# Turning the q and k projections: weights stationary, turned activations moving

## The chip, the core and the metric

The kernel runs on one core of one Trainium2 chip. The metric is the device time of one execution in microseconds; the kernel before took 894.64 us (median of 3 runs, 893.44 to 894.86). "PE" is TensorE, whose weight loads have a row of their own (PEld); DVE is VectorE, ACT is ScalarE, POOL is GpSimd, SP issues the DMAs.

## The reference, cut to what matters

Two layers on 256 positions of width 2048: a differential attention layer and a Conformer convolution layer, each on an RMS-normed input, then a last RMS norm. All is float32. The change lies in the attention layer:

```
xn = x * rsqrt(mean(x*x) + eps) * gain
q, k, v, gate = split(xn @ w_in)          # w_in 2048 x 8192, 8 heads, q and k 2 x 128 wide per head
q = q * 128**-0.5
s = q @ k.T + bias                        # per head two score maps of 256 x 256
p = softmax(s);  a = p[0] - lam * p[1];  o = a @ v      # v 256 wide per head
x = x + (rmsnorm(o) * head_gain * (1 - lambda_init) * silu(gate)) @ w_out
```

The convolution layer (a projection to 6144 columns, 31 taps, a layer norm, a projection back) is not touched.

## The kernel before

**Float32 by three products.** Each factor of a large product is split into a high part of type float32r (ACT copies it) and a low part, the rest (DVE or POOL subtracts). A product is then three matmuls, high by high, high by low and low by high, all added up in the same PSUM columns.

**Chunks.** A weight chunk is 512 input features (4 tiles `k` of 128) by 512 output columns. SP loads it, ACT makes `w_hi` (`high_part`, L422), DVE makes `w_lo` (`low_part`, L717; POOL does it in the late part of the kernel), and PE multiplies. Four buffers stand in a ring, so the parts of chunk i+4 are made while PE works on chunk i+1 to i+3. A group of 512 output columns takes four chunks. `project` (L1051) holds 128 positions of the turned activations as the stationary operand and moves 512 weight columns: 4 tiles by 2 position tiles by 3 products, 24 matmuls a chunk, each into one of two PSUM banks of `acc`. There are four such banks; groups use two of them in turn.

**A pair of heads.** The attention layer runs over 4 pairs of heads. A pair is 16 slots, one chunk each: slots 0 to 3 are q, 4 to 7 k, 8 to 11 v, 12 to 15 the gate. Each engine has a `pair_slot(j, i)` that says what it does in slot i beside its part of the ring. Pair 0 stands alone, pairs 1 and 2 are a loop, pair 3 stands alone.

**How q and k get turned.** For the scores q and k are wanted with the head's features on the partitions. `project` leaves positions on the partitions. So ACT empties q into `qk_rows` with the norm factor `rstd_q` of the position as its scale (slot 3, `empty_acc`, L490), PE turns the rows in 8 transposes of 128 by 128 after slot 5 (L1023), ACT writes `q_hi` from there (L484) and DVE `q_lo` (L770). The same happens to k in slots 7 and 9, with `rstd`. PE makes the scores after slots 10 and 11 (L1102 to L1104, 12 matmuls of 256 columns each time), DVE adds the bias (L791) and takes the maximum, ACT takes the exponential, DVE combines the two maps (slot 12, L815 and L817), PE turns the result after slot 13 and multiplies by v after slot 14 (L1125 to L1127).

**The norm factor.** The first projection starts before the norm factor is known, since the factor is applied afterwards. ACT squares the rows of x as they land (L474), takes a root (L480), DVE makes `rstd` (L739) and `rstd_q` (L765). In the kernel before only ACT's emptying of q waits for it.

**Order of the work.** The order on each engine is written out by hand, and semaphores join the engines: `w_free` counts chunks that PE is done with, `acc_free` emptied banks of `acc`, `a_full`/`a_free` and `d_full`/`d_free` the banks `a` and `d`.

Of the kernel before, what the change touches and what calls it, by code (L numbers as in the profile page):

```python
# [26 lines left out]
P = 128  # L27
SEQ = 256
# [47 lines left out]
def build(nc, x, x_turned, vectors, taps, final_gain, rel_bias, attn_w_in, attn_w_out, conv_w_in,  # L76
          conv_w_out, conv_b_out, onehot, out):
    with ExitStack() as ctx:  # L78
# [44 lines left out]
        with ExitStack() as one:  # L123
# [8 lines left out]
            with ExitStack() as two:  # L132
                m_rows = sb("m_rows", [P, ST, D], F32, two)
                qk_rows = sb("qk_rows", [P, ST, GW], F32, two)
# [4 lines left out]
                probs = sb("probs", [P, 4, 2, SEQ], F32, two)  # L139

                a_parts = [q[:].rearrange("p (h k) s -> p h k s", h=2) for q in q_parts]
                o_rows = qk_rows
# [51 lines left out]
        part_hi = sem("part_hi")  # L194
        max_ready, exp_done, a_ready = sem("max_ready"), sem("exp_done"), sem("a_ready")
# [37 lines left out]
        A_START, A_PER_PAIR = 2, 8  # L233
# [184 lines left out]
        def _(act):  # L418
# [73 lines left out]

            def pair_slot(j, i):
# [26 lines left out]
                if i == 5:  # L520
                    for f in range(2):
                        high_of_a(A + f, f, q_parts[0][:, 2 * f:2 * f + 2].rearrange("p a s -> p (a s)"))
                if i == 7:
                    empty_acc(G + 1, 1, qk_rows, ACT.Copy, rstd)
                if i == 9:
                    for f in range(2):
                        high_of_a(A + 2 + f, f, k_parts[0][:, 2 * f:2 * f + 2].rearrange("p a s -> p (a s)"))
                if i == 13:
                    for h in range(2):
                        high_of_a(A + 4 + h, h, a_parts[0][:, h].rearrange("p k s -> p (k s)"))  # L530
                if i == 14:
                    for st in range(ST):
                        empty_a(A + 6 + st, st, o_rows[:, st])
                    act.wait_ge(a_free, 2 + A + 8)
# [171 lines left out]
        def _(dve):  # L706
# [58 lines left out]
            dve.tensor_scalar(rstd_q, rstd, float(HD) ** -0.5, None, ALU.mult).then_inc(rstd_ready, 1)  # L765

            def low_of_a(j, n, par, parts):

                dve.wait_ge(part_hi, 8 * j + n + 1)
                dve.tensor_tensor(parts[1], bank_a[par][:], parts[0].bitcast(F32), ALU.subtract).then_inc(a_free, 1)  # L770

            def pair_slot(j, i):
                if i in (5, 9):
                    for f in range(2):
                        low_of_a(j, f + (0 if i == 5 else 2), f,
# [485 lines left out]
```

## Time and profile before

| | |
|---|---|
| time of the 3 runs | 893.44, 894.64, 894.86 us |
| profiled execution, first to last instruction (span) | 890.2 us; its time with what lies around the span is not recorded apart |
| PE busy | 871.8 us, 98% |
| PE weight loads busy | 708.1 us, 80% |
| DVE, ACT, POOL busy | 577.1 (65%), 452.1 (51%), 262.7 us (30%) |
| matmuls | 3968, each with a weight load of its own |
| mean granted clock of TensorE | 0.995 |
| DMA | 163.54 MB, mean 184 GB/s |

In the groups of instructions and in the time line below, a matmul's own duration overlaps that of the next (0.40 us for one, though the next starts 0.23 us later), since its end is modelled. What a matmul costs is therefore read from start to start.

### The profile page before, as it was taken

To read this page: it belongs to the slowest core of one execution; us is meant where nothing else is said; L and a number is where in the kernel's file an instruction comes from. 1 tells how busy PE (TensorE), PEld (TensorE's weight loads), DVE (VectorE), ACT (ScalarE), POOL (GpSimd) and SP (SyncE) were. 2 spreads that over 40 slices of the span, in tenths; PEclk is the share of its full clock that TensorE was granted. 3 is DMA by queue.
4 is the path that set the end of the run, shared out by engine and by line. 5 is a ranking of instruction groups with operands and counts; after the bars stand their busy time and mean duration, and the time that the engine had idled before them with its cause. 6 is when DMAs were issued, how large, how long until landed. Compare 5 with 4: busy or idle time off the path is not lost.

```text
span 890.2 us, 10496 instructions
## 1 busy us (share of the span) xinstructions
PE 871.8 (98%) x3968; PEld 708.1 (80%) x3968; DVE 577.1 (65%) x888; ACT 452.1 (51%) x583; POOL 262.7 (30%) x70
## 2 busy tenths in 40 slices
PE   8999999999999999999999999999999999988996
PEld 7788888888888888888888888888888888866875
DVE  6457544574448544576445536989988899495693
ACT  7746543546445633556444544544454455665532
POOL 0000000000000000000000017777777777647890
PEclk9999999999999999999999999999999999999998
DMA  9976566565664566544555455555555555436522
GB/s 325 395 257 216 160 208 179 181 172 177 188 185 136 159 198 189 181 150 142 190 188 185 146 189 187 173 167 183 189 172 163 185 189 186 146 103 237 191 83 95
DMA packets 97267, 163.54 MB, mean 184 GB/s; under 512 B 3232, under 2 KB 38304, under 8 KB 96712
## 3 DMA queue, kind: packets, MB, share of 16 engines
q1 hardware_dynamic: 96032, 161.29, 55.6%
q10 hardware_dynamic: 1192, 1.67, 0.5%
q8 instruction: 28, 0.46, 0.2%
q14 instruction: 15, 0.12, 0.0%
HBM read 160.83 MB, written 3.69 MB: 185 GB/s over the span
## 4 chain that ended last, share of the span: by engine, by line
issue 76%; POOL 20%; PE 2%; POOLq 1%; ACT 0%; DVE 0%; ACTq 0%
POOL sb_w_lo L413 20%; POOLq L78 1%; PE ps_acc L1060 1%; PE ps_acc L1062 1%; PE ps_acc L1061 1%; POOLq L412 0%; POOLq L410 0%; ACT sb_junk L685 0%; ACT sb_xs L701 0%; DVE sb_xs L1004 0%; ACTq L78 0%; POOLq L413 0%; POOL sb_ident L402 0%; POOL sb_uT L408 0%; ACT sb_small L697 0%
## 5 line engine op out<-in xcount | busy, mean ns | idle before, releaser
L422 ACT ACTIVATE sb_w_hi<-sb_w_raw 128x2048 fp32r<-128x2048 f32 x141 | 269.5, 1914 | 254.1 <-PE ps_acc L1062 244.8
L717 DVE TENSOR_TENSOR sb_w_lo<-sb_w_raw,sb_w_hi 128x2048 fp32r<-128x2048 f32 x85 | 194.7, 2291 | 155.6 <-ACT sb_w_hi L422 155.4
L413 POOL TENSOR_TENSOR sb_w_lo<-sb_w_raw,sb_w_hi 128x2048 fp32r<-128x2048 f32 x56 | 261.2, 4671 | 107.7 <-ACT sb_w_hi L422 107.7
L1060 PE MATMUL ps_acc<-sb_w_hi,sb_act_hi 128*128 128x512 f32 x640 | 254.4, 397 | 2.1 <-DVE sb_w_lo L753 2.1
L1062 PE MATMUL ps_acc<-sb_w_hi,sb_act_lo 128*128 128x512 f32 x640 | 252.6, 395 | 0.0
L1061 PE MATMUL ps_acc<-sb_w_lo,sb_act_hi 128*128 128x512 f32 x640 | 252.6, 395 | 0.0
L1060 PE MATMUL ps_acc<-sb_w_hi,sb_conv_hi 128*128 128x512 f32 x512 | 206.0, 402 | 6.9 <-DVE sb_conv_lo L960 5.8
L1062 PE MATMUL ps_acc<-sb_w_hi,sb_conv_lo 128*128 128x512 f32 x512 | 203.1, 397 | 0.0
L1061 PE MATMUL ps_acc<-sb_w_lo,sb_conv_hi 128*128 128x512 f32 x512 | 203.1, 397 | 0.0
L897 DVE SCALAR_TENSOR_TENSOR ps_d<-sb_uT,sb_dwT,ps_d 128x256 f32<-128x256 f32 x480 | 190.0, 485 | 0.0
L407 POOL MEMSET sb_uT<- 128x240 f32 x1 | 0.3, 307 | 497.1 <-PE ps_acc L1062 497.1
L1060 PEld LDWEIGHTS ps_acc<-sb_w_hi,sb_act_hi 128*128 128x128 f32 x640 | 120.0, 188 | 31.3 <-DVE sb_w_lo L753 2.4
L1062 PEld LDWEIGHTS ps_acc<-sb_w_hi,sb_act_lo 128*128 128x128 f32 x640 | 119.9, 187 | 29.4
L1061 PEld LDWEIGHTS ps_acc<-sb_w_lo,sb_act_hi 128*128 128x128 f32 x640 | 120.1, 188 | 27.9
L1060 PEld LDWEIGHTS ps_acc<-sb_w_hi,sb_conv_hi 128*128 128x128 f32 x512 | 96.7, 189 | 30.2 <-DVE sb_conv_lo L960 6.6
L1062 PEld LDWEIGHTS ps_acc<-sb_w_hi,sb_conv_lo 128*128 128x128 f32 x512 | 96.7, 189 | 23.3
L1061 PEld LDWEIGHTS ps_acc<-sb_w_lo,sb_conv_hi 128*128 128x128 f32 x512 | 96.7, 189 | 21.7
L911 DVE SCALAR_TENSOR_TENSOR sb_uT<-ps_a,sb_vec_all,sb_uT 128x256 f32<-128x256 f32 x16 | 7.8, 485 | 30.3 <-ACT sb_uT L286 30.1
L982 DVE TENSOR_TENSOR sb_xs<-sb_xs,sb_b_out_bc 128x512 f32<-128x512 f32 x8 | 18.9, 2402 | 8.4 <-DMA sb_gain_bc<-in_final_gain 8.4
L490 ACT ACTIVATE sb_qk_rows<-ps_acc,sb_small 128x512 f32<-128x512 f32 x16 | 10.1, 683 | 25.8 <-PE ps_acc L1062 25.4
L484 ACT ACTIVATE sb_q_hi<-ps_a 128x512 fp32r<-128x512 f32 x16 | 8.7, 595 | 28.1 <-PE ps_a L1023 28.1
L995 DVE TENSOR_TENSOR sb_xs<-sb_xs,sb_gain_bc 128x512 f32<-128x512 f32 x6 | 18.4, 3098 | 2.9 <-ACT sb_junk L685 2.9
(142 smaller groups left out, 531.5 us busy)
## 6 DMA issues: line engine op xcount, KB each, us to landing
sb_w_raw<-in_attn_w_in SPq DMA_DIRECT2D x61, 1024.0 KB, 5.4
sb_w_raw<-in_conv_w_in SPq DMA_DIRECT2D x64, 512.0 KB, 4.5
sb_w_raw<-in_attn_w_out SPq DMA_DIRECT2D x16, 1024.0 KB, 5.0
sb_w_raw<-in_conv_w_in SPq DMA_DIRECT2D x16, 1024.0 KB, 5.2
sb_w_raw<-in_conv_w_out SPq DMA_DIRECT2D x16, 1024.0 KB, 5.2
sb_w_raw<-in_attn_w_in SPq DMA_DIRECT2D x6, 512.0 KB, 8.7
sb_xT<-in_x_turned SPq DMA_DIRECT2D x4, 512.0 KB, 8.7
sb_xs<-in_x SPq DMA_DIRECT2D x2, 1024.0 KB, 15.8
```

The lines of the kernel that those rows point to most:

```text
L78: with ExitStack() as ctx:
L413: pool.tensor_tensor(w_lo[slot][:], w_raw[slot][:], w_hi[slot][:].bitcast(F32), ALU.subtract).then_inc(lo_ready_pool, 1)
L422: act.activation(w_hi[slot][:], w_raw[slot][:], ACT.Copy).then_inc(hi_ready, 1)
L484: act.activation(dst, bank_a[par][:], ACT.Copy).then_inc(part_hi, 1)
L490: act.activation(dst[:, st], acc[:, 2 * par + st], func, scale=scale[:, st:st + 1]).then_inc(acc_free, 1)
L717: dve.tensor_tensor(w_lo[slot][:], w_raw[slot][:], w_hi[slot][:].bitcast(F32), ALU.subtract).then_inc(lo_ready, 1)
L897: dve.scalar_tensor_tensor(out_, src, dwT[:, k, tap:tap + 1], out_, ALU.mult, ALU.add).then_inc(tap_done, 1)
L982: dve.tensor_tensor(cols, cols, b_out_bc[:, n * GW:(n + 1) * GW], ALU.add).then_inc(y_ready_pre, 1)
L995: dve.tensor_tensor(cols, cols, gain_bc[:, n * GW:(n + 1) * GW], ALU.mult).then_inc(gained, 1)
L1060: pe.matmul(into, left_hi, w_hi[i][:, k], start=(kt == 0), stop=False)
L1061: pe.matmul(into, left_hi, w_lo[i][:, k], start=False, stop=False)
L1062: ins = pe.matmul(into, left_lo, w_hi[i][:, k], start=False, stop=(kt == KT - 1))
```

## The change

PE's `project_turned` takes the place of `project` in slots 0 to 7: a 128-column piece of the weights is stationary, and the 256 turned activations move. So q and k come out with features on the partitions, and the rows, their emptying and their transposes go. The norm factor of a position now varies along the columns: for q it is applied where the bias is added (DVE, `scalar_tensor_tensor` with `rstd_q` per query position), for k DVE multiplies by `rstd_bc`, a tile that has the factors of all 256 positions on every partition. PE makes that tile once, after slot 4 of pair 0 (`spread_rstd`: ones by a diagonal matrix of the factors), and ACT copies it from PSUM. `q_hi` and `q_lo` are read straight from `acc`; `k_hi` and `k_lo` from `k_scaled`, which lies in `probs`. `o_rows` gets the memory of `qk_rows`.

```diff
-        A_START, A_PER_PAIR = 2, 8
+        A_START, A_PER_PAIR = 3, 4
...
 ScalarE
+            def high_of_q(j):
+                act.wait_ge(w_free, RING + NCH * (4 * j + 1))
+                for f in range(2):
+                    act.activation(q_parts[0][:, 2 * f:2 * f + 2].rearrange("p a s -> p (a s)"), acc[:, f], ACT.Copy
+                                   ).then_inc(q_hi_ready, 1)
...
                 if i == 3:
-                    act.wait_ge(rstd_ready, 2)
-                    act.wait_ge(m_ready, 4 * (j + 1))
-                    empty_acc(G, 0, qk_rows, ACT.Copy, rstd_q)
+                    high_of_q(j)
...
-                if i == 5:
+                if i == 8:
                     for f in range(2):
-                        high_of_a(A + f, f, q_parts[0][:, 2 * f:2 * f + 2].rearrange("p a s -> p (a s)"))
-                if i == 7:
-                    empty_acc(G + 1, 1, qk_rows, ACT.Copy, rstd)
-                if i == 9:
-                    for f in range(2):
-                        high_of_a(A + 2 + f, f, k_parts[0][:, 2 * f:2 * f + 2].rearrange("p a s -> p (a s)"))
+                        act.wait_ge(k_ready, 2 * j + f + 1)
+                        act.activation(k_parts[0][:, 2 * f:2 * f + 2].rearrange("p a s -> p (a s)"), k_scaled[:, f],
+                                       ACT.Copy).then_inc(k_hi_ready, 1)
...
-            act.wait_ge(rstd_ready, 2)
-            empty_acc(0, 0, qk_rows, ACT.Copy, rstd_q)
+            high_of_q(0)
             high_part(RING + 3, 3, 2)
+            act.wait_ge(a_full, 3)
+            act.activation(rstd_bc, bank_a[0][:, 0:SEQ], ACT.Copy).then_inc(a_free, 1)
+            act.wait_ge(a_free, 2 + 3)
...
 VectorE
             dve.tensor_scalar(rstd_q, rstd, float(HD) ** -0.5, None, ALU.mult).then_inc(rstd_ready, 1)
+            dve.wait_ge(consts_ready, 3)
+            for st in range(ST):
+                dve.tensor_scalar(rstd_diag[:, st * P:(st + 1) * P], ident[:], rstd[:, st:st + 1], None, ALU.mult
+                                  ).then_inc(rstd_diag_ready, 1)
+            dve.wait_ge(rstd_ready, 2)
...
+                if i == 3:
+                    for f in range(2):
+                        dve.wait_ge(q_hi_ready, 2 * j + f + 1)
+                        hi, lo = [part[:, 2 * f:2 * f + 2].rearrange("p a s -> p (a s)") for part in q_parts]
+                        dve.tensor_tensor(lo, acc[:, f], hi.bitcast(F32), ALU.subtract).then_inc(acc_free, 1)
+                if i == 7:
+                    if type(j) is int and j == 0:
+                        dve.wait_ge(a_free, 2 + 3)
+                    dve.wait_ge(w_free, RING + NCH * (4 * j + 2))
+                    for f in range(2):
+                        spread = rstd_bc.unsqueeze(1).to_broadcast([P, 2, SEQ])
+                        dve.tensor_tensor(k_scaled[:, f].rearrange("p (a s) -> p a s", a=2),
+                                          acc[:, 2 + f].rearrange("p (a s) -> p a s", a=2), spread, ALU.mult
+                                          ).then_inc(k_ready, 1)
+                if i == 8:
+                    for f in range(2):
+                        dve.wait_ge(k_hi_ready, 2 * j + f + 1)
+                        hi, lo = [part[:, 2 * f:2 * f + 2].rearrange("p a s -> p (a s)") for part in k_parts]
+                        dve.tensor_tensor(lo, k_scaled[:, f], hi.bitcast(F32), ALU.subtract).then_inc(acc_free, 1)
...
-                        dve.tensor_tensor(probs[:, hq], bank_d[hq % 2][:].rearrange("p (c s) -> p c s", c=2),
-                                          window, ALU.add).then_inc(d_free, 1)
+                        dve.scalar_tensor_tensor(probs[:, hq], bank_d[hq % 2][:].rearrange("p (c s) -> p c s", c=2),
+                                                 rstd_q[:, qt:qt + 1], window, ALU.mult, ALU.add).then_inc(d_free, 1)
...
 TensorE
+            def project_turned(i, par, hi, lo, halfway=None):
+                for k in range(CK):
+                    if k == CK // 2 and halfway:
+                        halfway()
+                    kt = i * CK + k
+                    for f in range(GW // P):
+                        into = acc[:, 2 * par + f // 2, (f % 2) * SEQ:(f % 2 + 1) * SEQ]
+                        left_hi, left_lo = w_hi[i][:, k, f * P:(f + 1) * P], w_lo[i][:, k, f * P:(f + 1) * P]
+                        pe.matmul(into, left_hi, hi[:, kt], start=(kt == 0 and f % 2 == 0), stop=False,
+                                  skip_group_check=True)
+                        pe.matmul(into, left_hi, lo[:, kt], start=False, stop=False, skip_group_check=True)
+                        ins = pe.matmul(into, left_lo, hi[:, kt], start=False, stop=(kt == KT - 1),
+                                        skip_group_check=True)
+                ins.then_inc(w_free, 1)
+
+            def spread_rstd():
+                free_a(2)
+                pe.wait_ge(rstd_diag_ready, 2)
+                pe.matmul(bank_a[0][:, 0:SEQ], ones[:], rstd_diag, start=True, stop=True).then_inc(a_full, 1)
...
-                project(i % NCH, t % 2, act_hi, act_lo, (lambda: second_half(i)) if head else None)
-                if i in (5, 9):
-
-                    pe.wait_ge(acc_free, 4 + 2 * (4 * j + (i - 1) // 4))
-                    for f in range(2):
-                        n = A + (0 if i == 5 else 2) + f
-                        free_a(n)
-                        for c in range(2):
-                            for st in range(ST):
-                                ins = turn(bank_a[f][:, c * SEQ + st * P:c * SEQ + (st + 1) * P],
-                                           qk_rows[:, st, (2 * f + c) * HD:(2 * f + c + 1) * HD])
-                        ins.then_inc(a_full, 1)
+                halfway = (lambda: second_half(i)) if head else None
+                if t < 2:
+                    project_turned(i % NCH, t % 2, act_hi, act_lo, halfway)
+                else:
+                    project(i % NCH, t % 2, act_hi, act_lo, halfway)
                 if i in (10, 11):
                     if i == 10:
-                        pe.wait_ge(a_free, 2 + A + 4)
+                        pe.wait_ge(acc_free, 4 + 2 * (4 * j + 2))
...
                 if i == 2:
                     sums_and_line()
+                if i == 4:
+                    spread_rstd()
```

## Rows read from the trace of the kernel before

**Rows 1.** Page: busy us, share of the span, instructions, of each engine.
```profile
PE 871.8 (98%) x3968; PEld 708.1 (80%) x3968; DVE 577.1 (65%) x888; ACT 452.1 (51%) x583; POOL 262.7 (30%) x70
```
**Rows 2.** Stretches: us; PE, PEld, DVE, ACT, POOL busy; PE clock; DMA share; GB/s.
```profile
112.00:210.00 98.00, 98.00 (x458) 80.17 (x457) 52.98 (x53) 49.06 (x61) 0.00 (x0) 1.00 0.58 176
...
775.00:812.00 37.00, 31.25 (x130) 24.35 (x129) 31.97 (x32) 26.07 (x38) 19.61 (x5) 0.95 0.27 86
```
**Rows 3.** Groups of PE: names, shapes, count | busy us, mean ns | idle us before, releasers.
```profile
L1060 PE MATMUL ps_acc<-sb_w_hi,sb_act_hi 128*128 128x512 f32 x640 | 254.4, 397 | 2.1 <-DVE sb_w_lo L753 2.1
...
L1060 PEld LDWEIGHTS ps_acc<-sb_w_hi,sb_act_hi 128*128 128x128 f32 x640 | 120.0, 188 | 31.3 <-DVE sb_w_lo L753 2.4 <-issue 0.9
...
L1023 PE MATMUL ps_a<-sb_ident,sb_qk_rows 128*128 128x128 f32 x64 | 8.3, 272 | 0.0
...
L1125 PEld LDWEIGHTS ps_a<-sb_v_hi,sb_q_hi 128*128 128x128 f32 x32 | 6.1, 191 | 0.2
```
**Rows 4.** Time line of PE, pair 0, slots 8 to 10: start us, us, instruction.
```profile
59.93 0.39 PE L1060 MATMUL ps_acc<-sb_w_hi,sb_act_hi 128*128 128x512 f32 x1
...
67.40 0.40 PE L1062 MATMUL ps_acc<-sb_w_hi,sb_act_lo 128*128 128x512 f32 x1
67.64 1.03 PE L1023 MATMUL ps_a<-sb_ident,sb_qk_rows 128*128 128x128 f32 x8
68.43 0.48 PE L1060 MATMUL ps_acc<-sb_w_hi,sb_act_hi 128*128 128x512 f32 x1
68.75 0.39 PE L1061 MATMUL ps_acc<-sb_w_lo,sb_act_hi 128*128 128x512 f32 x1
```
**Rows 5.** Time line of PE, pair 0, after slot 14: the product with v.
```profile
100.26 0.28 PE L1125 MATMUL ps_a<-sb_v_hi,sb_q_hi 128*128 128x256 f32 x1
...
100.72 0.28 PE L1126 MATMUL ps_a<-sb_v_lo,sb_q_hi 128*128 128x256 f32 x1
...
103.12 0.40 PE L1060 MATMUL ps_acc<-sb_w_hi,sb_act_hi 128*128 128x512 f32 x1
```
**Rows 6.** Time line of the head, three engines: the norm factor, and slot 5's start.
```profile
36.05 1.93 ACT L474 ACTIVATE sb_probs<-sb_xs 128x2048 f32<-128x2048 f32 x1 [0.60 <-DMA sb_xs<-in_x]
...
38.75 0.40 PE L1060 MATMUL ps_acc<-sb_w_hi,sb_act_hi 128*128 128x512 f32 x1
...
40.07 0.17 DVE L765 TENSOR_SCALAR sb_small<-sb_small 128x2 f32<-128x2 f32 x1
...
40.37 0.79 ACTq L518 DMA_DIRECT2D window_scratch<-line_scratch  x1
```
**Rows 7.** Time line, layer norm: diagonals on DVE, then their spreading on PE.
```profile
770.89 0.48 DVE L903 TENSOR_SCALAR sb_diag<-sb_ident,sb_ln_stat 128x128 f32<-128x128 f32 x2
...
773.29 1.03 PE L1189 MATMUL ps_d<-sb_diag,sb_ones 128*128 128x256 f32 x4
...
773.97 0.58 PE L1060 MATMUL ps_acc<-sb_w_hi,sb_conv_hi 128*128 128x512 f32 x1
...
774.38 0.40 PE L1061 MATMUL ps_acc<-sb_w_lo,sb_conv_hi 128*128 128x512 f32 x1
```
**Rows 8.** Time line of pair 0: three hand-overs to PE, maker and user.
```profile
56.63 1.26 ACT L490 ACTIVATE sb_qk_rows<-ps_acc,sb_small 128x512 f32<-128x512 f32 x2 [3.29 <-PE ps_acc L1062]
...
74.11 0.28 PE L1102 MATMUL ps_d<-sb_k_hi,sb_q_hi 128*128 128x256 f32 x1
...
66.10 2.29 DVE L717 TENSOR_TENSOR sb_w_lo<-sb_w_raw,sb_w_hi 128x2048 fp32r<-128x2048 f32 x1 [4.08 <-ACT sb_w_hi L422]
...
82.57 0.40 PE L1060 MATMUL ps_acc<-sb_w_hi,sb_act_hi 128*128 128x512 f32 x1
...
92.05 0.48 DVE L817 SCALAR_TENSOR_TENSOR sb_probs<-sb_probs,sb_small 128x256 f32<-128x256 f32 x1
...
93.78 1.03 PE L1023 MATMUL ps_a<-sb_ident,sb_probs 128*128 128x128 f32 x8
```
**Rows 9.** Groups of DVE and ACT, columns as in rows 3.
```profile
L791 DVE TENSOR_TENSOR sb_probs<-ps_d,sb_bias_w 128x512 f32<-128x512 f32 x16 | 11.0, 689 | 12.8 <-PE ps_d L1104 12.8
...
L801 DVE SCALAR_TENSOR_TENSOR sb_v_lo<-ps_acc,sb_small,sb_v_hi 128x512 fp32r<-128x512 f32 x8 | 5.6, 745 | 0.0
```

More of the change, by code:

```diff
@@ L133, in build @@
                 m_rows = sb("m_rows", [P, ST, D], F32, two)
-                qk_rows = sb("qk_rows", [P, ST, GW], F32, two)
+                o_rows = sb("o_rows", [P, ST, GW], F32, two)
+                rstd_bc = m_rows[:, ST - 1, D - SEQ:D]
+                rstd_diag = o_rows[:, 0, 0:SEQ]
                 q_parts = [sb(f"q_{part}", [P, 4, SEQ], F32R, two) for part in ("hi", "lo")]
@@ L139, in build @@
                 probs = sb("probs", [P, 4, 2, SEQ], F32, two)
+                k_scaled = probs[:, 0:2].rearrange("p a c s -> p a (c s)")
                 a_parts = [q[:].rearrange("p (h k) s -> p h k s", h=2) for q in q_parts]
-                o_rows = qk_rows
                 bias_w = sb("bias_w", [P, 2, BW], F32, two)
@@ L194, in build @@
         part_hi = sem("part_hi")
+        q_hi_ready, q_lo_ready, k_hi_ready, k_lo_ready, k_ready = (
+            sem("q_hi_ready"), sem("q_lo_ready"), sem("k_hi_ready"), sem("k_lo_ready"), sem("k_ready"))
+        rstd_diag_ready = sem("rstd_diag_ready")
         max_ready, exp_done, a_ready = sem("max_ready"), sem("exp_done"), sem("a_ready")
@@ L770, in low_of_a @@
                 dve.tensor_tensor(parts[1], bank_a[par][:], parts[0].bitcast(F32), ALU.subtract).then_inc(a_free, 1)
             def pair_slot(j, i):
-                if i in (5, 9):
+                if i == 3:
                     for f in range(2):
-                        low_of_a(j, f + (0 if i == 5 else 2), f,
-                                 [part[:, 2 * f:2 * f + 2].rearrange("p a s -> p (a s)")
-                                  for part in (q_parts if i == 5 else k_parts)])
+                        dve.wait_ge(q_hi_ready, 2 * j + f + 1)
+                        hi, lo = [part[:, 2 * f:2 * f + 2].rearrange("p a s -> p (a s)") for part in q_parts]
+                        dve.tensor_tensor(lo, acc[:, f], hi.bitcast(F32), ALU.subtract).then_inc(acc_free, 1)
@@ L778, in pair_slot @@
+                if i == 8:
[3 more added lines that the diff above has]
+                        dve.tensor_tensor(lo, k_scaled[:, f], hi.bitcast(F32), ALU.subtract).then_inc(acc_free, 1)
                 if i == 13:
                     for h in range(2):
-                        low_of_a(j, 6 + h, h, [part[:, h].rearrange("p k s -> p (k s)") for part in a_parts])
+                        low_of_a(j, 2 + h, h, [part[:, h].rearrange("p k s -> p (k s)") for part in a_parts])
@@ L1116, in pair_slot @@
                     pe.wait_ge(acc_free, 4 + 2 * (4 * j + 3))
-                    pe.wait_ge(a_free, 2 + A + 6)
+                    pe.wait_ge(a_free, 2 + A + 2)
                     for qt in range(ST):
-                        free_a(A + 6 + qt)
+                        free_a(A + 2 + qt)
                         for h in range(2):
```

14 lines of the change are left out of this document (7 added, 7 removed).

## The prediction

> **What bounds the kernel now.** I read the page's busy times first: PE is busy 98% of the span [rows 1]. A busy PE need not be a full one, so next came the stretches: over a whole pair of heads PE is busy 98.00 of 98.00 us at granted clock 1.00, while DVE and ACT work about half of it [rows 2]. Then the groups of PE: 640 matmuls of the attention layer's first product had 2.1 us of idle time ahead of them, all at the very start [rows 3]. So in the attention layer each nanosecond that PE gains or loses in its own stream moves the end, as long as nobody is late for PE. Later stages follow PE in order and shift with it; only between 775 and 812 us does PE idle (31.25 busy of 37) [rows 2], and that part waits for the layer norm, which starts from work that shifts as a whole.
>
> The third thing to read is the time line from start to start. 32 matmuls of 512 columns lie between 59.93 and 67.40: 7.47/32 = 0.2334 us each [rows 4]. 256 columns are seen in the product with v: 20 of them from 100.72 to 103.12, 0.1200 us each, while the first four of the block (100.26 to 100.72) take 0.115 [rows 5]. Half the columns do not take half the time.
>
> **The change part by part, on PE.**
>
> Transposes go. In rows 4 eight transposes start at 67.64, the next matmul at 68.43, and that one takes 0.32 instead of 0.2334 to its successor. Cost of a block: 0.79 + 0.09 = 0.88 us. The group has 64 transposes [rows 3], thus 8 blocks: 8 x 0.876 = **-7.0 us** (unrounded starts). No other work hides them: PE was never idle there.
>
> Narrow matmuls come. q and k are 8 slots of 24 matmuls in 4 pairs, 768 matmuls of 512 columns; each becomes two of 256. At 0.1200 that is 2 x 0.1200 - 0.2334 = 0.0066 us each, x 768 = **+5.1 us**. This is the term to doubt, since 1 ns on the pace is 1536 x 0.001 = 1.5 us. Bounds from near rows: the whole block with v (100.26 to 103.12, 24 matmuls, 0.1192) gives +3.8; 0.121 gives +6.6. Far ones: the block's first four (0.115) would give -2.6; transposes at 0.79/8 = 0.099 are shorter still; loads that did not overlap (0.191 each [rows 3]) would give 768 x (0.382 - 0.2334) = +114. I take 0.1200: same shape, same triple of products into the same columns, same change of stationary operand, and the pace is flat from the fifth matmul to the last.
>
> The spreading of the norm factor comes, in two parts. First the matmul: in the layer norm two such products are 4 records from 773.29 to 773.97, and the matmul behind them takes 0.41 to its successor (774.38) instead of 0.23 [rows 7]. One product is half of the records: about 0.24 plus 0.18, **+0.4 us** (bounds 0.3 and 0.9, the latter being the cost of both).
>
> Second, a new wait, on PE itself. PE stands in slot order, so at the end of slot 4 of pair 0 it waits for `rstd_diag_ready`, and everything behind it waits too. Slot 5 began at 38.75 [rows 6]; five slots of narrow matmuls push that by 5 x 24 x 0.0066 = 0.8 to 39.55. The factor comes from x's second half: landing (36.05, where ACT waited 0.60 for the DMA), squares, root, reciprocal, `rstd_q` at 40.07 + 0.17 [rows 6]. Nothing of that chain runs through PE, so it does not move. Two diagonals take 0.48 on DVE [rows 7]: ready at about 40.73. PE waits 40.73 - 39.55 = **+1.2 us**, and this is not regained, since PE is full afterwards. Bounds: 0.6 if x lands before ACT wants it, 2.2 if it lands 1 us later. With the old code only ACT waited for the factor, with no one late behind it.
>
> Sum on PE: -7.0 + 5.1 + 0.4 + 1.2 = **-0.3 us**.
>
> **The other engines, costed at nothing.** DVE adds two multiplications per pair (PSUM and a repeated operand, as the bias addition: 0.69 each [rows 9]) and turns four additions into a form with one more factor (0.689 to 0.745 [rows 9], +0.06 each); ACT loses four copies per pair (1.26 for two [rows 8]). What could become late:
> - k for the scores. Before, ACT emptied k from 56.63 on; now DVE multiplies then (1.4 us), makes the low part of a chunk (2.3), ACT copies (1.2), DVE subtracts (1.3 or so): done some 6 us after 56.6, and the first score matmul stood at 74.11 [rows 8]. 11 us of cover.
> - The tightest hand-over I found: the last combination of the maps ends at 92.05 + 0.48 = 92.53, PE turns it from 93.78 [rows 8], 1.25 us of cover. The dearer addition stands twice in that chain: 0.11. If both additions doubled (+1.4) the cover would be gone and 0.1 us lost per pair.
> - ACT now copies `rstd_bc` after a weight chunk's high part, then issues the window DMA: it stood at 40.37 [rows 6] and goes to about 43.5. SP waits for that DMA before the loads of slot 12 on, so DVE's `w_lo` of slot 12 moves from 66.10 to about 69; PE wants it at 82.57 [rows 8]. Covered.
>
> The span would go from 890.2 to 889.9. The time of the profiled execution itself is not given apart; the three runs lie 3.2 to 4.7 us above its span, and I leave that as it is: 894.64 - 0.3 = **894.3 us**.
>
> A rule of the Trainium skill against the row: "TensorE: Matmul & The Clock Gate", section "Back-to-back issue gap", has back-to-back matmuls cost their columns at 2.4 GHz and about 2.5 ns on top, 215.8 ns for 512 columns and 109.2 for 256. By the page the narrow form would cost 768 x 2.6 ns = 2.0 us (an estimate), and the time would be 891.2 us. The trace disagrees with both of its figures (233.4 and 120.0).
>
> **Rivals.**
>
> A, slower: the long stream of narrow matmuls is paced by its weight loads. Place: slots 0 to 7 of each pair, 384 narrow matmuls in a row, where the trace before has at most 24. For it: with 512 columns the load side had 31.3 us of idle over 640 loads, in the block with v 0.2 us over 32 [rows 3], so the loads have no slack left and the fast start of the block is used up after four. Against: the pace is then flat at 0.1200. A load took 188 ns in the wide stream and 191 in the block with v [rows 3]; if loads set the pace, one more such step of 1.6% makes 0.1219 and +2.9 us: **897.2 us**. It decides for slower from a pace of 0.1214 on (2.1 us over my sum). "Perfetto Trace Analysis" in the Trainium skill, section "Identifying the Most-Contended Engine", would judge how full TensorE is by its useful work and the busy share of its weight loads; the trace agrees that the loads are what has least room here.
>
> B, faster: no stall in the head (x lands sooner or ACT gets to it sooner) and the pace of the whole block with v, 0.1192: -0.3 - 1.2 - 1.3 = -2.8, **891.8 us**. For it: each chunk may begin with some loads in hand. Against: the 0.60 wait for x in rows 6 is only half of the stall.
>
> C, the late idle stretch falls otherwise. Between 775 and 812 us PE idled 5.75 us and the granted clock averaged 0.95 [rows 2]: 5% of 37 us is missing, so for some 3.7 us TensorE ran at 1.2 instead of 2.4 GHz, right after a long idle time, and lost half of them, 1.8 us. After a shift this may be absent or come twice: **892.5 or 896.1 us**. The runs of before already spread by 1.4 us.
>
> D, much faster: the pace of the block's first four, 0.115 [rows 5], holds throughout, because loads run ahead of the matmuls: -7.0 - 2.6 + 0.4 + 1.2 = -8.0, **886.6 us**. Against it: that lead is gone from the fifth matmul on, in the one block of 24 shown.
>
> **How the numbers follow.** What a measurement of this kernel can tell from no change is about 0.2%, 1.8 us: faster is below 892.85, slower above 896.43. Chances: the sum as worked out 0.57 (its own range 892.9 to 896.4); A 0.18; B 0.12; D 0.03; C 0.10, half each way. Faster: 0.12 + 0.03 + 0.05 = 0.20. Slower: 0.18. Same: 0.57 + 0.05 = 0.62. The range 891.7 to 897.3 takes in B, C and the nearer half of A; it leaves out D and the far half, 0.12.
>
> **What would show it.** In the profile after: no transposes of `qk_rows`; narrow matmuls start 0.120 us apart, from slot to slot 5.76 instead of 5.60 us; a pair takes 98.0 - 1.75 + 1.28 = 97.5 us; PE idles once, about 1.2 us, near 39.6 us, released by DVE's diagonals. I would be wrong if the pace lies outside 0.119 to 0.1214, if PE idles anywhere else in the attention layer, or if the stall is over 3 us.

## The result and the profile after

The kernel after took 888.87 us (median of 4 runs, 888.79 to 889.78), the kernel before beside it 894.06 (4 runs, 893.44 to 894.86): ratio 0.9947, 95% interval 0.9935 to 0.9959. The 55 executions of before on record fall into three groups: 6 at 892.0 to 892.2 us, 29 at 893.3 to 893.8 and 20 at 894.6 to 895.1. So after is 5.2 us faster where the forecast was 0.3, and lies below the range's low end of 891.7. The prediction was wrong. The profiled execution of after took 888.85 us with a span of 886.9, so 2.0 us lie around a span.

The page's busy times of after, which answer to [rows 1], and the groups of PE and its weight loads (columns as in [rows 3]):

```profile
PE 868.8 (98%) x4674; PEld 739.7 (83%) x4674; DVE 581.0 (66%) x898; ACT 443.9 (50%) x568; POOL 262.6 (30%) x70
```
```profile
L1105 PE MATMUL ps_acc<-sb_act_hi,sb_w_hi 128*128 128x256 f32 x512 | 144.3, 282 | 2.3 <-DVE sb_w_lo L763 2.3
...
L1108 PEld LDWEIGHTS ps_acc<-sb_act_hi,sb_w_lo 128*128 128x128 f32 x512 | 97.0, 189 | 0.0
L1105 PEld LDWEIGHTS ps_acc<-sb_act_hi,sb_w_hi 128*128 128x128 f32 x512 | 96.8, 189 | 3.5 <-DVE sb_w_lo L763 2.5 <-issue 0.9
L1107 PEld LDWEIGHTS ps_acc<-sb_act_lo,sb_w_hi 128*128 128x128 f32 x512 | 96.7, 189 | 0.2
```

The 1536 narrow matmuls are there, and in their stream the load side has almost no idle time left (0.0 and 0.2 us, and 3.5 at starts), as rival A said. But the pace is another one than A's. In the time line of PE these are the first matmuls of two neighbouring slots of pair 1, 48 matmuls apart, and then the first of pairs 1 and 2, in after and in the first profile of before:

```profile
120.41 0.28 PE L1105 MATMUL ps_acc<-sb_act_hi,sb_w_hi 128*128 128x256 f32 x1
126.07 0.28 PE L1105 MATMUL ps_acc<-sb_act_hi,sb_w_hi 128*128 128x256 f32 x1
```
```profile
109.10 0.28 PE L1105 MATMUL ps_acc<-sb_act_hi,sb_w_hi 128*128 128x256 f32 x1
...
205.75 0.28 PE L1105 MATMUL ps_acc<-sb_act_hi,sb_w_hi 128*128 128x256 f32 x1
```
```profile
108.73 0.39 PE L1060 MATMUL ps_acc<-sb_w_hi,sb_act_hi 128*128 128x512 f32 x1
...
206.71 0.39 PE L1060 MATMUL ps_acc<-sb_w_hi,sb_act_hi 128*128 128x512 f32 x1
```

A slot takes 5.66 us instead of the predicted 5.76: 117.8 ns a matmul as the mean over the stream. A pair takes 96.65 us instead of the predicted 97.5; in before it took 97.98. The end of slot 4 in pair 0, three engines:

```profile
39.52 0.17 DVE L775 TENSOR_SCALAR sb_small<-sb_small 128x2 f32<-128x2 f32 x1
...
39.60 0.47 DVE L778 TENSOR_SCALAR sb_o_rows<-sb_ident,sb_small 128x128 f32<-128x128 f32 x2
39.66 0.28 PE L1108 MATMUL ps_acc<-sb_act_hi,sb_w_lo 128*128 128x256 f32 x1
...
40.22 0.67 PE L1116 MATMUL ps_a<-sb_o_rows,sb_ones 128*128 128x256 f32 x2 [0.28 <-DVE sb_o_rows L778]
40.54 0.47 PE L1105 MATMUL ps_acc<-sb_act_hi,sb_w_hi 128*128 128x256 f32 x1
40.84 0.28 PE L1107 MATMUL ps_acc<-sb_act_lo,sb_w_hi 128*128 128x256 f32 x1
```

The new wait is where it was expected, released by DVE's diagonals, but costs 0.44 (40.22 less 39.66 and one pace). Slot 5 begins at 40.54, 1.8 later than in [rows 6]. The stretch from just behind that to the end of the last pair, columns as in [rows 2]:

```profile
44.00:405.00 361.00, 360.94 (x2299) 324.33 (x2298) 207.87 (x218) 180.31 (x229) 0.00 (x0) 1.00 0.55 181
```

PE is late for nobody and waits for nobody in it. So after begins slot 5 1.8 us behind the profile of before, gains some 1.3 in each pair, and ends 3.4 earlier by the spans (890.2 and 886.9). The other 1.8 us of the 5.2 are not in these two profiles at all: they lie between the profiled execution of before and the median of its runs.

### The profile page after: what moved, and what is told of

Read it like the earlier page. It is cut to its first block, busy times and chain, and to the rows that moved or that the text cites. A ratio compares the mean times of both kernels' runs of the same rounds, so it can differ in the third digit from the quotient of the medians.

```text
span 886.9 us, 11869 instructions
## 1 busy us (share of the span) xinstructions
PE 868.8 (98%) x4674; PEld 739.7 (83%) x4674; DVE 581.0 (66%) x898; ACT 443.9 (50%) x568; POOL 262.6 (30%) x70
## 4 chain that ended last, share of the span: by engine, by line
PE 90%; DVE 4%; DMA 3%; ACT 2%; issue 1%; SPq 0%; ACTq 0%
PE ps_acc L1090 22%; PE ps_acc L1091 22%; PE ps_acc L1092 22%; PE ps_acc L1105 6%; PE ps_acc L1108 6%; PE ps_acc L1107 6%; DMA sb_xs<-in_x 2%; PE ps_a L1053 2%; DMA sb_xT<-in_x_turned 1%; DVE sb_conv_lo L990 1%; PE ps_d L1053 1%; DVE sb_w_lo L727 0%; ACT sb_uT L622 0%; PE ps_a L1172 0%; PE ps_a L1171 0%
## 5 line engine op out<-in xcount | busy, mean ns | idle before, releaser
L1090 PE MATMUL ps_acc<-sb_w_hi,sb_act_hi 128*128 128x512 f32 x384 | 152.4, 397 | 0.0
L1092 PE MATMUL ps_acc<-sb_w_hi,sb_act_lo 128*128 128x512 f32 x384 | 151.5, 394 | 0.0
L1091 PE MATMUL ps_acc<-sb_w_lo,sb_act_hi 128*128 128x512 f32 x384 | 151.4, 394 | 0.0
L1105 PE MATMUL ps_acc<-sb_act_hi,sb_w_hi 128*128 128x256 f32 x512 | 144.3, 282 | 2.3 <-DVE sb_w_lo L763 2.3
L1108 PE MATMUL ps_acc<-sb_act_hi,sb_w_lo 128*128 128x256 f32 x512 | 143.5, 280 | 0.0
L1107 PE MATMUL ps_acc<-sb_act_lo,sb_w_hi 128*128 128x256 f32 x512 | 143.4, 280 | 0.0
L1105 PEld LDWEIGHTS ps_acc<-sb_act_hi,sb_w_hi 128*128 128x128 f32 x512 | 96.8, 189 | 3.5 <-DVE sb_w_lo L763 2.5
L1108 PEld LDWEIGHTS ps_acc<-sb_act_hi,sb_w_lo 128*128 128x128 f32 x512 | 97.0, 189 | 0.0
L1107 PEld LDWEIGHTS ps_acc<-sb_act_lo,sb_w_hi 128*128 128x128 f32 x512 | 96.7, 189 | 0.2
L1091 PEld LDWEIGHTS ps_acc<-sb_w_lo,sb_act_hi 128*128 128x128 f32 x384 | 72.0, 187 | 16.5
```

Source lines behind the costliest of these rows:

```text
L1090: pe.matmul(into, left_hi, w_hi[i][:, k], start=(kt == 0), stop=False)
L1091: pe.matmul(into, left_hi, w_lo[i][:, k], start=False, stop=False)
L1092: ins = pe.matmul(into, left_lo, w_hi[i][:, k], start=False, stop=(kt == KT - 1))
L1105: pe.matmul(into, left_hi, hi[:, kt], start=(kt == 0 and f % 2 == 0), stop=False, skip_group_check=True)
L1107: pe.matmul(into, left_hi, lo[:, kt], start=False, stop=False, skip_group_check=True)
L1108: ins = pe.matmul(into, left_lo, hi[:, kt], start=False, stop=(kt == KT - 1), skip_group_check=True)
```

## Experiments: the head, the wait and the transposes

**The kernel before once more** (no edit). "Head" is what comes up to slot 5 of pair 0; a "cold head" is one in which TensorE runs part of slot 0 at the lower of its two clocks, a "warm" one has none of that.

> The kernel before, unchanged, profiled once more. In its first profile TensorE ran slot 0 at full clock; in four of the five profiles since (the changed kernel and variants) it ran 3.4 to 6.8 us of slot 0 at 1.2 GHz. Theory H (such a loss at the head moves everything behind it in the kernel before, and is hidden in the changed kernel, where the end of slot 4 waits for the norm factor anyway): if the head runs at 1.2 GHz here, slot 5 begins 1.5 to 2.8 us after its 38.75 us of the first profile and the span is longer by about as much, 891.7 to 893 us; if it does not, span 890 to 891. Rival (the kernel before loses its time only late, between 775 and 860 us): slot 5 begins within 0.3 us of 38.75 whatever the span.

893.73 us, span 891.9. In the time line of PE, at its start and at slot 5:

```profile
9.43 0.50 PE L1060 MATMUL ps_acc<-sb_w_hi,sb_act_hi 128*128 128x512 f32 x1 [2.13 <-DVE sb_w_lo L753]
...
10.81 0.63 PE L1062 MATMUL ps_acc<-sb_w_hi,sb_act_lo 128*128 128x512 f32 x1
11.24 0.63 PE L1060 MATMUL ps_acc<-sb_w_hi,sb_act_hi 128*128 128x512 f32 x1
11.66 0.63 PE L1061 MATMUL ps_acc<-sb_w_lo,sb_act_hi 128*128 128x512 f32 x1
...
40.34 0.39 PE L1060 MATMUL ps_acc<-sb_w_hi,sb_act_hi 128*128 128x512 f32 x1
```

PE idles 2.13 us, works on, and then its matmuls stand 0.43 apart instead of 0.233: the lower of the two clocks. The stretches from 8 to 24 us (columns as in [rows 2]) of this execution, then of the first profile of before:

```profile
8.00:24.00 16.00, 14.57 (x56) 11.66 (x57) 13.05 (x19) 12.24 (x19) 0.00 (x0) 0.89 1.04 377
```
```profile
8.00:24.00 16.00, 14.61 (x63) 11.83 (x64) 13.07 (x19) 12.21 (x19) 0.00 (x0) 1.00 1.04 377
```

Granted clock 0.89 against 1.00, 56 matmuls against 63. Slot 5 begins at 40.34 against 38.75: 1.6 us, which nothing later gives back. Around the span lie 1.8 us, so the first profile of before, with its span of 890.2, was an execution of about 892.0, in the quickest of the three groups; this one, with 893.73, lies in the middle one.

**More warm-up matmuls ahead of the first weights**, in before, in after, and in after with the spreading moved from slot 4 to slot 6:

```diff
-WARM_UP = 12
+WARM_UP = 18
```
```diff
-                if i == 4:
+                if i == 6:
```

> The kernel before with 18 instead of 12 warm-up matmuls, which shortens TensorE's idle time ahead of slot 0 from 2.5 to about 1 us. Theory H: slot 0 runs at 2.4 GHz, and the time falls by what the head lost on average, 1 to 2 us below the kernel before. Rival: the warm-up only delays slot 0, same time or up to 1 us slower.

> The changed kernel with 18 warm-up matmuls. Theory H: no gain, since slot 5 begins when the norm factor is there, at about 40.5 us, with a cold or a warm head; the wait at the end of slot 4 grows from 0.4 to 1.3 us or more; 888.9 us within 0.5 us. Rival: it gains as much as the kernel before does from the same step, 1 to 2 us.

> The changed kernel with the spreading of the norm factor after slot 6 of pair 0 instead of slot 4, two slots (11 us) later. Theory W (the end of slot 4 waits for the norm factor, at a fixed time of about 40.2 us in the trace, and TensorE is full afterwards): the wait goes, and as much as it was is gained: 0.44 us where the first slot ran at the low clock as in the changed kernel's profile, up to 2 us where it did not; 0.4 to 2.0 us faster than the changed kernel. Rival: something later absorbs it (the DVE waits for the copy of the factor in slot 7, and k for the scores comes late): same time within 0.3 us.

> The changed kernel with the spreading of the norm factor after slot 6 and 18 warm-up matmuls. Theory H: neither the cold head nor the wait is left, slot 5 begins near 38.9 us instead of 40.5, and the time is 1.2 to 1.7 us below the changed kernel, 887.2 to 887.7 us. Rival: the late idle stretch takes it back, 888.9 us.

Before with the longer warm-up: 892.14 us (11 runs; ratio 0.9982, 0.9973 to 0.9991), 1.5 faster. After with it: 888.66 (5 runs; 0.9944, 0.993 to 0.9958), no faster than 888.87. After with the late spreading alone: 889.23 (5 runs, 887.64 to 890.36), a miss, no gain either; in its profile the lower clock took more of slot 0 than in after, and slot 5 began at 41.49. With both: 887.36 (5 runs, 887.03 to 888.25; 0.9933, 0.9919 to 0.9947). PE at the end of slot 4, after with warm-up alone, then both edits:

```profile
38.76 0.28 PE L1108 MATMUL ps_acc<-sb_act_hi,sb_w_lo 128*128 128x256 f32 x1
40.24 0.67 PE L1116 MATMUL ps_a<-sb_o_rows,sb_ones 128*128 128x256 f32 x2 [1.20 <-DVE sb_o_rows L778]
40.56 0.47 PE L1105 MATMUL ps_acc<-sb_act_hi,sb_w_hi 128*128 128x256 f32 x1
```
```profile
38.45 0.28 PE L1105 MATMUL ps_acc<-sb_act_hi,sb_w_hi 128*128 128x256 f32 x1
```

With a warm head PE comes earlier and waits longer (its last matmul of slot 4 starts at 38.76, so by the count that gave 0.44 the wait is 1.36; 1.20 in the bracket goes by modelled ends), and slot 5 begins at 40.56, as with the cold head (40.54). So the cold head and the wait for the norm factor hide each other: in after each alone is free to remove and nothing comes of it; both together give 2.1 us at slot 5 and 1.5 at the end (the spreading matmul still comes, now behind slot 6). In before the cold head costs 1.5 in full.

**The transposes put back**, on a constant tile, in two blocks a pair:

```diff
+                if i in (5, 9):
+                    pe.wait_ge(a_free, 2 + A)
+                    for f in range(2):
+                        for c in range(2):
+                            for st in range(ST):
+                                turn(bank_a[f][:, c * SEQ + st * P:c * SEQ + (st + 1) * P], ident[:])
```

> The changed kernel with the 64 transposes put back at their old places (8 after slots 5 and 9 of each pair), turning the identity into a bank that nobody reads; so it pays for them and has nothing from them. Term of the prediction: 8 x 0.88 = 7.0 us more, 895.9 us. Rival (beside narrow matmuls a block costs less, since the matmul behind it loses less): 8 x 0.8 = 6.4 us.

895.86 us (10 runs; ratio 1.0019, 1.001 to 1.0029): 7.0 above after. One block in its time line of PE:

```profile
46.42 1.03 PE L1053 MATMUL ps_a<-sb_ident 128*128 128x128 f32 x8
47.21 0.36 PE L1105 MATMUL ps_acc<-sb_act_hi,sb_w_hi 128*128 128x256 f32 x1
47.41 0.28 PE L1107 MATMUL ps_acc<-sb_act_lo,sb_w_hi 128*128 128x256 f32 x1
```

0.79 from start to start and 0.20 for the matmul behind it: the term of -7.0 stands.

**The kernel after once more** (no edit).

> The changed kernel, unchanged, timed beside the kernel before on one chip. Theory H: 888.7 to 889.0 us against 893.6, a ratio of 0.9945 within 0.001, since the kernel before loses some 1.5 us at a cold head in most executions and the changed one hides it.

888.80 us (5 runs, 888.17 to 888.94) against 893.74; ratio 0.9939 (0.9926 to 0.9953).

## Experiments: what sets the pace of the narrow matmuls

In the trace of after the scores and the product with v still take 120.0 ns from start to start, the projections 117.8, and slots 1 and 2 of pair 0 took 113.3. Three paces for one shape. The first matmuls of slots 1 and 2, 48 apart:

```profile
16.32 0.28 PE L1105 MATMUL ps_acc<-sb_act_hi,sb_w_hi 128*128 128x256 f32 x1
...
21.76 0.28 PE L1105 MATMUL ps_acc<-sb_act_hi,sb_w_hi 128*128 128x256 f32 x1
```

**A small matmul early; no small matmul at all.** First an added matmul of 32 x 8 stationary values ahead of slot 0; then the one small matmul that both kernels have, padded to 128 x 128.

```diff
+            pe.matmul(bank_d[0][0:HEADS, 0:P], ones[0:BUCKETS, 0:HEADS], ones[0:BUCKETS, :], start=True, stop=True)
```
```diff
-                pe.matmul(bank_a[1][0:HEADS, :], table[:], hot[:], start=True, stop=True).then_inc(a_full, 1)
+                pe.matmul(bank_a[1][:], table[:], hot[:], start=True, stop=True).then_inc(a_full, 1)
```

> The changed kernel with one more matmul of 32 rows by 8 columns (128 columns moving) right after the warm-up, ahead of slot 0; its result is used by nobody. In the changed kernel's profile the narrow matmuls start 113.3 ns apart in slots 1 and 2 of pair 0 and 117.8 ns apart from slot 4 on, and between the two stands the bias table's matmul of 32 rows by 8 columns. Theory S (a matmul of that small shape leaves TensorE in a state in which the next loads come slower): slots 1 and 2 now run at 117.8 ns too, 5.65 us a slot. Rival F (the first instructions of the program are quicker, whatever they are): slots 1 and 2 stay at 113.3 ns, 5.44 us a slot. Time within 0.1% of the changed kernel by both, 888.9 us.

> The changed kernel with the bias table padded with zeros to 128 by 128 and its one-hot rows to 128, so that no matmul of a small shape is left. Theory S: every narrow matmul after slot 2 runs at 113.3 ns instead of 117.8, and the scores and the product with v (120.0) as well or nearer to it: 1344 x 4.4 ns = 5.9 us, and 4 x 48 x some 6 ns = 1.2 us more, so about 882 us. Rival F: pace unchanged at 117.8 ns, time 888.9 us within 0.15%.

888.96 us (one run) and 888.76 (4 runs, 888.05 to 889.84). In both, all projections run at 117.8, in slots 1 and 2 too, and the scores at 120.0: 117.8 needs no small matmul ahead of it. The 113.3 in the head of after is a matter of the single execution: after profiled once more ran its slots 1 and 2 at 117.8, and the kernel with both the late spreading and the longer warm-up ran them at 113.3 again. In both profiles with 113.3 the change to 117.8 came right behind the matmuls that stand between slots 2 and 3; what they have to do with it is not shown.

**Other operands; another order.** In pairs 0 and 3 matmuls of q's and k's slots were replaced (`narrow` takes the order and the tiles; its results there are not q and k): in the first kernel by k's tiles stationary under the activations, by the weights stationary under k's tiles, and by 12 matmuls in a row into the same columns; in the second by 256-column matmuls of the old orientation, by another order of the three products, and by high-high taken twice in place of low-high, so that the stationary operand changes each third time only.

```diff
+                    if type(j) is int and j == PAIRS - 1 and t == 0:
+                        narrow(i % NCH, t % 2, K_THEN_F, parts_left, act_right)
+                    elif type(j) is int and j == PAIRS - 1 and t == 1:
+                        narrow(i % NCH, t % 2, K_THEN_F, w_left, parts_right)
+                    elif type(j) is int and j == 0 and t == 1:
+                        narrow(i % NCH, t % 2, F_THEN_K, w_left, act_right)
```
```diff
+                    if type(j) is int and j == PAIRS - 1 and t == 0:
+                        narrow(i % NCH, t % 2, ((0, 0), (1, 0), (0, 1)))
+                    elif type(j) is int and j == PAIRS - 1 and t == 1:
+                        narrow(i % NCH, t % 2, ((0, 0), (0, 1), (0, 0)))
+                    elif type(j) is int and j == 0 and t == 1:
+                        narrow_rows(i % NCH, t % 2)
```

> One look at three narrow streams side by side, the rest as in the changed kernel (117.8 ns there; scores and product with v 120.0). Pair 3 slots 0 to 3: the stationary operand comes from k_parts instead of the weight chunk (q of pair 3 is then not computed). Pair 3 slots 4 to 7: the moving operand comes from k_parts instead of the turned activations (k of pair 3 is then not computed). Pair 0 slots 4 to 7: same products, but 12 matmuls in a row stay on the same 256 PSUM columns before the next, instead of 3. Theory M (where the operands lie: the tiles that the scores read are slower to read): the first or the second runs at 120.0 ns, 5.76 us a slot, the third at 117.8, 5.65 us. Theory O (how long the stream stays on the same PSUM columns, as the product with v does for 6): the third at 120.0, the other two at 117.8. Theory N (neither; the pace grows only after a wide stream): all three at 117.8.

> Three more narrow streams in one look. Pair 0 slots 4 to 7: positions stationary and 256 weight columns moving, the old orientation at the new width (k of pair 0 comes out unturned, so its scores are not those of the reference). Pair 3 slots 0 to 3: the order of the products changed to high-high, low-high, high-low, so that no two matmuls in a row have the same stationary operand. Pair 3 slots 4 to 7: high-high, high-low, high-high, so that the stationary operand changes only every third matmul (the low weight part of k in pair 3 is left out). Theory L (a repeated stationary operand is loaded for less): the second slower than 117.8 ns, the third faster. Theory R (the orientation counts: weights moving cost more than activations moving): the first at 120.0 ns. Theory N: all three at 117.8 ns, 5.65 us a slot.

Slot to slot on PE, 48 matmuls each; the name after the arrow is the moving operand, the next the stationary one. First kernel, k stationary, then k moving; second kernel, old orientation, then changed order:

```profile
308.33 0.28 PE L1121 MATMUL ps_acc<-sb_act_hi,sb_k_hi 128*128 128x256 f32 x1
314.09 0.28 PE L1121 MATMUL ps_acc<-sb_act_hi,sb_k_hi 128*128 128x256 f32 x1
...
331.05 0.28 PE L1121 MATMUL ps_acc<-sb_k_hi,sb_w_hi 128*128 128x256 f32 x1
336.49 0.28 PE L1121 MATMUL ps_acc<-sb_k_hi,sb_w_hi 128*128 128x256 f32 x1
```
```profile
45.98 0.28 PE L1134 MATMUL ps_acc<-sb_w_lo,sb_act_hi 128*128 128x256 f32 x1
51.42 0.28 PE L1134 MATMUL ps_acc<-sb_w_lo,sb_act_hi 128*128 128x256 f32 x1
...
313.12 0.28 PE L1120 MATMUL ps_acc<-sb_act_hi,sb_w_hi 128*128 128x256 f32 x1
318.77 0.28 PE L1120 MATMUL ps_acc<-sb_act_hi,sb_w_hi 128*128 128x256 f32 x1
```

120.0 and 113.3; 113.3 and 117.7. The same columns 12 times running, the changed orders and the rarer change of the stationary operand all kept 117.8. Only other tiles, and the same tiles in exchanged roles, changed the pace; the old orientation, which theory R had slower, was quicker.

**The tiles moved.** What a tile has of its own is its place in a partition's memory: as laid out, weight tiles begin at byte 65,664, activations at 135,360, k at 196,800. An unused tile of 64, 128 or 192 bytes ahead of the activations shifts these and all behind them; two more kernels change the order of tiles.

```diff
         o_stat = sb("o_stat", [P, 16])
+        pad = sb("pad", [P, 16])        # 64 bytes; 32 for 128, 48 for 192
```

> All tiles from the turned activations on lie 64 bytes further in each partition; the weight tiles stay. Theory A (the offset in a row decides the pace: the activation, q, k and v tiles begin 64 bytes off a multiple of 128, the weight tiles do not): with all of them on a multiple of 128 the projections of q and k leave 117.8 ns, and the scores and the product with v leave 120.0, most likely for 113.3; the time then is near 882. Theory B (the stretch of the memory in which a tile lies decides): nothing changes, 117.8 and 120.0, time 888 to 890.

> The tiles of q and of k change places (k now from byte 188,608 of a partition, q from 196,800). Theory B, by the moving operand (it costs when the moving tile lies below some byte between 167,000 and 196,800, and not above): the scores, with q moving from the upper place, take 113.3 ns instead of 120.0, and so does the product with v, whose moving tile is q's. Theory B, by closeness (it costs when both operands lie near each other, or in the same stretch): the scores keep 120.0, the product with v too, with both operands in the upper stretch. Theory A: nothing changes. Projections in all: 117.8. Time 887 to 890.

> The weight tiles (high and low parts) lie first in a partition, from byte 16,512 to 82,048 instead of 65,664 to 131,200; the activations stay. Theory B, by the moving operand alone: projections keep 117.8 ns, time 888 to 890. Theory B, by closeness: the weights are now 53,000 bytes or more from the activations, and the pace goes to 113.3 ns: 1536 x 4.5 ns = 6.9 us less, about 882; the wide matmuls may gain as well (233.4 before). Theory A: nothing changes, since the weights keep their offset in a row.

> The turned activations and all tiles behind them lie 128 bytes further (e12 was 64 bytes, and took the projections from 117.8 to 118.7 ns in the first pair and to 120.0 in the others). Theory A (the moving tile's offset in a row decides): a third pace, or one of 113.3, 117.8 and 120.0 held through all pairs, and another offset again gives another. Theory D (the offset only sets how the stream falls into step with its weight loads, and any disturbance can do it): the pace stays within 117.8 to 120.0, with changes between pairs or slots that no tile explains. Time 882 for 113.3, 888 to 890 otherwise.

> The same with 192 bytes, which puts the moving tiles at the same offset in 256 bytes as the weight tiles, that ran at 113.3 ns as moving operand in the trial stream of e10. Theory A: 113.3 ns in the projections of q and k, 1536 x 4.5 ns = 6.9 us less, near 882. Theory D: 117.8 to 120.0, time 888 to 890.

Exchanging q with k, and laying the weights first, changed no pace (889.6 and 888.86 us, one run each): which stretch of the memory a tile lies in is not it. (In the scores it is k that moves, not q as that expectation had it; both changed place, and 120.0 stayed.) The shifts did change it, for both shapes: 889.96, 880.28 and 878.76 us. The wide matmuls of the last, 29 starts apart, and its narrow ones, 48 apart:

```profile
60.24 0.39 PE L1092 MATMUL ps_acc<-sb_w_lo,sb_act_hi 128*128 128x512 f32 x1
...
66.81 0.39 PE L1091 MATMUL ps_acc<-sb_w_hi,sb_act_hi 128*128 128x512 f32 x1
...
120.40 0.28 PE L1106 MATMUL ps_acc<-sb_act_hi,sb_w_hi 128*128 128x256 f32 x1
126.16 0.28 PE L1106 MATMUL ps_acc<-sb_act_hi,sb_w_hi 128*128 128x256 f32 x1
```

6.57/29 = 226.6 ns against 233.4 in [rows 4], and 120.0. I had expected 113.3 for the narrow ones and nothing of the wide ones: the right place, the wrong shape.

**Distance or place, and the kernel before with the same shift.** In the first kernel below the weights are shifted by 192 bytes as well; the second is before with the 192 bytes ahead of the activations.

```diff
+        pad = sb("pad", [P, 48])
         w_hi = [sb(f"w_hi{i}", [P, CK, GW], F32R) for i in range(RING)]
```

> The kernel after, with weight tiles and activations both 192 bytes further: the activations lie where e16 had them, the weights keep their old distance from them. If the activations' own offset decides: paces as in e16, 227.3 and 120.0 ns, about 879. If the offset between stationary and moving tile decides: as without any shift, 233.4 and 117.8 ns, about 889. If neither alone: another pair of paces.

> The kernel before, with the 192 bytes of e16. In e16 the wide matmuls took 227.3 ns instead of 233.4 and the narrow ones 120.0 instead of 117.8: 2688 x 6.1 - 1536 x 2.2 = 13.0 us less, of which 10 were seen. Theory A (offsets set the pace of both shapes): the kernel before has 3456 wide matmuls and no long narrow stream, so 3456 x 6.1 = 21.1 us less, 872 to 874, and the change would then cost 5 us instead of winning 5. Theory D (falling into step): the wide pace stays at 233.4 here, since the stream is interrupted in other places, 893 to 894.

With both shifted, wide and narrow on PE:

```profile
59.77 0.39 PE L1092 MATMUL ps_acc<-sb_w_lo,sb_act_hi 128*128 128x512 f32 x1
...
66.53 0.40 PE L1091 MATMUL ps_acc<-sb_w_hi,sb_act_hi 128*128 128x512 f32 x1
...
120.17 0.28 PE L1106 MATMUL ps_acc<-sb_act_hi,sb_w_hi 128*128 128x256 f32 x1
125.82 0.28 PE L1106 MATMUL ps_acc<-sb_act_hi,sb_w_hi 128*128 128x256 f32 x1
```

233.1 and 117.7 ns, 890.0 us: everything as without a shift. So the activations' own place is not what counts; the distance between the two operands' tiles explains this pair of shifts. Before with the shift, wide:

```profile
59.78 0.39 PE L1062 MATMUL ps_acc<-sb_w_lo,sb_act_hi 128*128 128x512 f32 x1
...
66.36 0.39 PE L1061 MATMUL ps_acc<-sb_w_hi,sb_act_hi 128*128 128x512 f32 x1
```

226.9 ns, and 875.36 us (5 runs, 873.77 to 876.8) against 893.34 for before; ratio 0.9797 (0.9781 to 0.9814): 18.0 us from an unused tile, 3 less than 3456 x 6.1 made it. Most of the 3 are lost in the convolution layer: from its first matmul to its last PE takes 376.99 us in this profile and 383.71 in the second one of before, 6.7 less where 1536 x 6.1 would be 9.4. Before with the shift is the quickest kernel of all here, and 3.4 below the kernel after with the same shift (one run, on another chip). The paces say why: two narrow matmuls at 120.0 now stand for one wide at 227.3, 768 x 0.0127 = +9.8 us against the -7.0 of the transposes. Placed like this, the change costs time, by the paces and by that one run.

The paces by the distance of the activation tiles from the weight tiles, remainder by 256 (means of starts that follow one another, behind 100 us):

| remainder | kernel | wide, ns | narrow, ns |
|---|---|---|---|
| 64 | before, after, both shifted | 233.4 | 117.8 |
| 128 | after + 64 bytes | 232.6 | 120.0 (118.7 in pair 0) |
| 192 | after + 128 bytes | 229.8 (229 to 233 by slot) | 117.8 (113.3 up to slot 4 of pair 0) |
| 0 | after, before + 192 bytes | 227.3 | 120.0 |

The scores, the product with v and the trial stream with k stationary have remainder 0 too, and 120.0. Two trial streams seem not to fit: k's tiles moving over the weights, and the old orientation with 256 columns, both have 64 and ran at 113.3. But 113.3 is also what after itself took with 64 in slots 1 and 2. What holds for every slot of narrow matmuls at full clock here is coarser: at 0 and 128 its pace was 118.5 to 120.0, at 64 and 192 it was 117.8 or 113.3. Why the distance matters, and what picks between 113.3 and 117.8 at the same remainder, stays open.

## Why the prediction was wrong, step by step

- **Narrow matmuls, +5.1: mis-sized.** The step "I take 0.1200: same shape, same triple of products" failed. At 117.8 ns the term is 768 x (2 x 0.1178 - 0.2334) = +1.7. The product with v has the same shape but its operands lie at another distance, and it kept its 120.0 in after. The near bounds (0.1192 to 0.121) and the sign of being wrong (outside 0.119 to 0.1214) missed it; only the far bound of 0.115, left out of the sum, lay on the other side. The choice rested on likeness of shape, and likeness of shape did not carry.
- **"I leave that as it is: 894.64 - 0.3": failed.** The span shown was one of a quick execution: 1.8 to 2.0 us lie around a span, not 3.2 to 4.7. Before's second profile, in the middle group, has a stretch at the lower clock in its head that the first one lacks; without it before's median is 1.5 lower (longer warm-up). 894.64 itself lies in the uppermost group, and what that group has on top no profile of before shows.
- **The wait, +1.2: the place right, the size near by luck.** With a warm head it was 1.36, but both of its ends came sooner than in the sum: PE was there at 38.88 instead of 39.55, since the narrow matmuls came quicker, and the spreading matmul started at 40.24 instead of 40.73, since the chain of the factor moved after all (`rstd_q` at 39.52 in after, 40.07 in [rows 6]; why x's second half was there half a microsecond sooner is open). And it is no cost to the median: with the cold head PE comes later and the same factor is waited for less (0.44 in after). What the cold head costs before, the wait mostly hides in after.
- **Transposes, -7.0: right**, +7.0 when put back. **The spreading matmul, +0.4: about right**: 0.32 to the next start (40.22 to 40.54), and that one takes 0.30 instead of 0.12: +0.5. The prediction's own rows give that too: half of the 0.68 in [rows 7] is 0.34, not 0.24.
- **Covers, costed at nothing: held.** PE is busy 360.94 of 361 us behind slot 5, so the later parts of k, the dearer bias addition and the later window DMA delayed nobody.
- **Rivals.** A was right that the load side has no slack left, but the pace it took from that (0.1219) was wrong; that the loads set the pace is not shown. B and D had the pace below 0.1200, as it was, but at 0.1192 and 0.115, and the stall that B leaves out was there. C had no part in these two profiles: from the first matmul of the convolution layer to the last PE takes 383.60 us in before and 383.75 in after. It does happen: in three variants (padded table, k before q, both tiles shifted) that stretch took 384.9 to 385.2, and the granted clock from 800 to 820 us was 0.83 there against 0.91 in after.

The sum for an execution with a warm head is then -7.0 + 1.7 + 0.5 + 1.4 = -3.4; the two kernels with the longer warm-up stand 892.14 - 888.66 = 3.5 apart. With the 1.5 of the cold head that is 5.0 of the 5.2. So the forecast change of -0.3 missed by 4.9, of which 3.4 are the pace and some 1.5 the cold head.

The prediction also read a page for more than it says. The section "Back-to-back issue gap" of "TensorE: Matmul & The Clock Gate" in the Trainium skill calls the 2.5 ns on top of the columns the gap of an isolated matmul, and has other figures for a stream in which each matmul has a weight load of its own. So 891.2 us is not the page's time for this stream.

## What to carry to other kernels

Before a matmul stream is reshaped to save some ns on each, look at where its two operands' tiles lie: an unused tile of 192 bytes was worth 18 us here, over three times the change, and turned the change's gain into a loss. A pace read from one pair of tiles isn't that of another pair of the same shape. And a profile is one execution: compare its span with the others' before its head is taken as usual, and look whether a new wait hides under a delay that is there anyway.

## What was not expected of the hardware

- The start-to-start time of a matmul changed with the distance between its stationary and its moving tile, tried in steps of 64 bytes: 227.3 to 233.4 ns for 512 columns and 117.8 to 120.0 for 256 in the pairs behind the first. Remainder 0 is the best for 512 columns and, with 128, the worst for 256.
- With the shorter warm-up PE idled about 2 us ahead of slot 0, and TensorE went to the lower clock behind that (0.43 us between wide matmuls) in 12 of the 17 profiles, the kernel before among those in which it did and in which it did not. In the 12 PE had idled 2.04 to 3.24 us, in the other 5 1.87 to 2.07. It costs before 1.5 us. With six more warm-up matmuls (0.66 to 1.60 us idle) it did not happen in the three profiles taken.
